# Expert products with the tokens stationary and the weights moving 512 columns wide, prompt tokens in fp32 on four column tiles

## The diff under test

The roles of the operands are swapped for the 128 sample tokens. The tokens (high or low part, 128 x 128 per block) are stationary and the split weights move 512 columns at a time, three matmuls per block of the contraction. A piece is now 512 columns of a weight matrix (2 MB), six pieces per expert, four raw buffers; a unit of splitting is a quarter of a piece with the same 1,024 elements per partition as a tile before. The 32 prompt tokens are no longer split: at the end of each piece they are stationary in fp32 on each of four column tiles of 32 and the raw fp32 weights move past them, 128 columns to a tile, so a raw buffer is free only when this product is done too. Results now have tokens on partitions. The output of the down product needs no transpose; the hidden activations are transposed by TensorE (five transposes for each half) and split again on ScalarE and VectorE. The loops over the experts are unrolled.

```diff
-    WIDTH = 2 * P
-    PIECES = 3 * D // WIDTH
-    RAW = PIECES // 2
-    FIRST_DOWN_PIECE = 2 * D // WIDTH
-    RING, BANKS = 12, 3
-    AHEAD = 10
-    DVE_AHEAD = 7
+    WIDTH = 512
+    G0, U0, G1, U1, D0, D1 = range(6)
+    PIECES = 6
+    UNITS = 4
+    QUADS = P // CAP_P
+    RAW, RING, BANKS = 4, 10, 3
+    AHEAD, DVE_AHEAD = 9, 7
...
-        w_hi = [st.sb(f"w_hi{i}", [P, KC, P], F32R) for i in range(RING)]
-        w_lo = [st.sb(f"w_lo{i}", [P, KC, P], F32R) for i in range(RING)]
+        w_hi = [st.sb(f"w_hi{i}", [P, 2, WIDTH], F32R) for i in range(RING)]
+        w_lo = [st.sb(f"w_lo{i}", [P, 2, WIDTH], F32R) for i in range(RING)]
...
-        xT = st.sb("xT", [P, KC, X_COLS], F32R)
-        hT = st.sb("hT", [P, KC, H_COLS], F32R)
-        g, gs, us = (st.sb(n, [P, 2, SLOTS]) for n in ("g", "gs", "us"))
-        yT = st.sb("yT", [P, 2, SLOTS])
+        x_hi, x_lo = st.sb("x_hi", [P, KC, CAP_S], F32R), st.sb("x_lo", [P, KC, CAP_S], F32R)
+        h_hi, h_lo = st.sb("h_hi", [P, KC, CAP_S], F32R), st.sb("h_lo", [P, KC, CAP_S], F32R)
+        xT_p, hT_p = st.sb("xT_p", [P, KC, CAP_P]), st.sb("hT_p", [P, KC, CAP_P])
+        gs, h = st.sb("gs", [P, WIDTH]), st.sb("h", [P, WIDTH])
+        gs_p, h_p = st.sb("gs_p", [P, P]), st.sb("h_p", [P, P])
         y_s, y_p = st.sb("y_s", [P, D]), st.sb("y_p", [CAP_P, D])
-        out = [st.ps(f"out{i}", [P, 512]) for i in range(BANKS)]
+        out = [st.ps(f"out{i}", [P, WIDTH]) for i in range(BANKS)]
...
+        prompt_bank = st.ps("prompt_bank", [P, 4, P])
+        out_p2, H_p = prompt_bank[:, 0:2, :], prompt_bank[:, 2, :]
+        H = st.ps("H", [P, 4, P])
         X = st.ps("X", [P, 3, 512])
-        Y = [st.ps(f"Y{b}", [P, 4, P]) for b in range(2)]
...
+        def sp_load(sp, q):
+            e, p = divmod(q, PIECES)
+            if q >= RAW:
+                last = UNITS * (q - RAW) + UNITS - 1
+                if lo_by_pool(last - 3) and not lo_by_pool(last):
+                    sp.wait_ge(*lo_done(AHEAD - 1))
+                sp.wait_ge(*lo_done(last))
+                sp.wait_ge(s["prompt_done"], q - RAW + 1)
+            w = w_d if is_down(p) else (w_g, w_u)[p % 2]
+            c = (p - D0 if is_down(p) else p // 2) * WIDTH
+            sp.dma_start(raw[q % RAW][:], w[e, :, c:c + WIDTH].rearrange("(k p) n -> p k n", p=P)).then_inc(loaded[q % RAW], 16)
...
+        def split_hi(act, u):
+            if u >= LAST:
+                return
+            src, q = unit(u)
+            if u >= RING:
+                act.wait_ge(s["unit_done"], u - RING + 1)
+            act.wait_ge(loaded[q % RAW], 16 * (q // RAW + 1))
+            nc.scalar.activation(w_hi[u % RING][:], src, ACT.Copy).then_inc(s["w_hi_ready"], 1)
...
-        def dve_yT(dve, e, d, first):
-            t = FIRST_DOWN + d
-            if d >= 2 or not first:
-                dve.wait_ge(s["y_turned"], KC * e + d - 1)
-            dve.wait_ge(s["tile_done"], TILES * e + t + 1 + CR)
-            nc.vector.tensor_reduce(yT[:, d % 2, :], halves(t), AX.X, ALU.add).then_inc(s["yT_ready"], 1)
...
+        def act_gate(act, e, pair):
+            n, q = 2 * e + pair, PIECES * e + 2 * pair
+            sample_done(act, q)
+            if n:
+                act.wait_ge(s["h_made"], n)
+                act.wait_ge(s["h_p_made"], n)
+            nc.scalar.activation(gs[:], out[q % BANKS][:], ACT.Silu).then_inc(s["gated"], 1)
+            act.wait_ge(s["prompt_done"], q + 1)
+            nc.scalar.activation(gs_p[:], out_p2[:, q % 2, :], ACT.Silu).then_inc(s["gated_p"], 1)
+        def dve_h(dve, e, pair):
+            n, q = 2 * e + pair, PIECES * e + 2 * pair + 1
+            sample_done(dve, q)
+            dve.wait_ge(s["gated"], n + 1)
+            if n:
+                dve.wait_ge(s["h_turned"], n)
+            nc.vector.tensor_tensor(h[:], out[q % BANKS][:], gs[:], ALU.mult).then_inc(s["h_made"], 1)
+            dve.wait_ge(s["prompt_done"], q + 1)
+            dve.wait_ge(s["gated_p"], n + 1)
+            nc.vector.tensor_tensor(h_p[:], out_p2[:, q % 2, :], gs_p[:], ALU.mult).then_inc(s["h_p_made"], 1)
+        def pe_turn_h(pe, e, pair):
+            n = 2 * e + pair
+            pe.wait_ge(s["h_made"], n + 1)
+            pe.wait_ge(s["h_p_made"], n + 1)
+            if n:
+                pe.wait_ge(s["h_lo_ready"], n)
+                pe.wait_ge(s["h_p_ready"], n)
+            for k in range(4):
+                nc.tensor.transpose(H[:, k, :], h[:, k * P:(k + 1) * P], C.ident[:])
+            nc.tensor.transpose(H_p, h_p[:], C.ident[:]).then_inc(s["h_turned"], 1)
+        def act_h(act, e, pair):
+            n = 2 * e + pair
+            act.wait_ge(s["h_turned"], n + 1)
+            nc.scalar.activation(h_hi[:, 4 * pair:4 * pair + 4, :], H[:], ACT.Copy).then_inc(s["h_hi_ready"], 1)
+        def dve_turned_h(dve, e, pair):
+            n, ks = 2 * e + pair, slice(4 * pair, 4 * pair + 4)
+            dve.wait_ge(s["h_turned"], n + 1)
+            nc.vector.tensor_copy(hT_p[:, ks, :], H_p.rearrange("p (k c) -> p k c", c=CAP_P)).then_inc(s["h_p_ready"], 1)
+            dve.wait_ge(s["h_hi_ready"], n + 1)
+            nc.vector.tensor_tensor(h_lo[:, ks, :], H[:], h_hi[:, ks, :].bitcast(F32), ALU.subtract).then_inc(s["h_lo_ready"], 1)
+        def act_y(act, e, d):
+            n, q = 2 * e + d, PIECES * e + D0 + d
+            sample_done(act, q)
+            if d == 0 and e:
                 act.wait_ge(s["added_s"], 16 * e)
                 act.wait_ge(s["added_p"], 16 * e)
-            c = slice(d * P, (d + 1) * P)
-            st.stand(act)
-            nc.scalar.activation(y_s[:, c], Y[d % 2][:, 0, :], ACT.Copy, scale=gate_s[:, bass.ds(e, 1)])
-            nc.scalar.activation(y_p[:, c], Y[d % 2][0:CAP_P, 1, :], ACT.Copy, scale=gate_p[:, bass.ds(e, 1)]).then_inc(s["y_moved"], 1)
+            nc.scalar.activation(y_s[:, d * WIDTH:(d + 1) * WIDTH], out[q % BANKS][:], ACT.Copy,
+                                 scale=gate_s[:, e:e + 1]).then_inc(s["y_s_moved"], 1)
+            act.wait_ge(s["prompt_done"], q + 1)
+            for j in range(QUADS):
+                rows, c = slice(j * CAP_P, (j + 1) * CAP_P), d * WIDTH + j * P
+                mv = nc.scalar.activation(y_p[:, c:c + P], out_p2[rows, q % 2, :], ACT.Copy, scale=gate_p[rows, e:e + 1])
+            mv.then_inc(s["y_p_moved"], 1)
...
-        def pe_turn_y(pe, e, d):
-            pe.wait_ge(s["yT_ready"], KC * e + d + 1)
-            pe.wait_ge(s["y_moved"], KC * e + d - 1 + CR)
-            nc.tensor.transpose(Y[d % 2][:, 0, :], yT[:, d % 2, 0:CAP_S], C.ident[:])
-            nc.tensor.transpose(Y[d % 2][0:CAP_P, 1, :], yT[:, d % 2, CAP_S:], C.ident[:]).then_inc(s["y_turned"], 1)
...
+        def pe_units(pe, e, p, i):
+            q = PIECES * e + p
+            u = UNITS * q + i
+            hi, lo = (h_hi, h_lo) if is_down(p) else (x_hi, x_lo)
+            pe.wait_ge(*lo_done(u))
+            if i == 0:
+                pe_bank_free(pe, q)
+            if is_down(p) and i % 2 == 0:
+                pe.wait_ge(s["h_lo_ready"], 2 * e + i // 2 + 1)
+            for k in (2 * i, 2 * i + 1):
+                a, b = w_hi[u % RING][:, k % 2, :], w_lo[u % RING][:, k % 2, :]
+                nc.tensor.matmul(out[q % BANKS][:], hi[:, k, :], a, start=(k == 0), stop=False)
+                nc.tensor.matmul(out[q % BANKS][:], lo[:, k, :], a, start=False, stop=False)
+                mm = nc.tensor.matmul(out[q % BANKS][:], hi[:, k, :], b, start=False, stop=(k == KC - 1))
+            mm.then_inc(s["unit_done"], 1)
+        def pe_prompt(pe, e, p):
+            q = PIECES * e + p
+            src = hT_p if is_down(p) else xT_p
+            pe_prompt_free(pe, q)
+            if p == G1:
+                pe.wait_ge(s["h_p_ready"], 2 * e + 1)
+            if is_down(p):
+                pe.wait_ge(s["h_p_ready"], 2 * e + 2)
+            else:
+                pe.wait_ge(s["x_p_ready"], 3 * (e + 1))
             for k in range(KC):
-                if t == FIRST_DOWN:
-                    pe.wait_ge(s["h_ready"], KC * e + k + 1 + CR)
-                nc.tensor.matmul(bank[:, 0:2 * SLOTS], w_hi[i][:, k, :], B[:, k, :], start=(k == 0), stop=False)
-                mm = nc.tensor.matmul(bank[:, SLOTS:2 * SLOTS], w_lo[i][:, k, :], B[:, k, 0:SLOTS], start=False,
-                                      stop=(k == KC - 1))
-            mm.then_inc(s["tile_done"], 1)
-        def pe_expert(pe, e, first, last):
-            for t in range(TILES):
-                if t == 0:
-                    pe.wait_ge(s["xT_lo"], 3 * (e + 1))
-                pe_tile(pe, e, t, xT if t < FIRST_DOWN else hT)
-                if t == 0 and not first:
-                    pe_turn_y(pe, e - 1, KC - 1)
-                if t > FIRST_DOWN:
-                    pe_turn_y(pe, e, t - FIRST_DOWN - 1)
-                if t == TURN_X and not last:
-                    pe_turn_x(pe, e + 1)
-            if last:
-                pe_turn_y(pe, e, KC - 1)
+                for j in range(QUADS):
```

(246 more changed lines are left out.)

51 lines of the change are left out of this document (5 added, 46 removed).

## What the kernel has to compute

```python
def expert_choice_ffn(x, w_r, w_g, w_u, w_d):
    ...
    C = CAPACITY_FACTOR * T // N_EXPERTS
    xt = x.reshape(T, D)
    aff = jax.nn.softmax(jnp.einsum('td,de->te', xt, w_r).astype(jnp.float32), axis=-1)
    gate, idx = lax.top_k(aff.T, C)
    xe = xt[idx]
    h = jax.nn.silu(jnp.einsum('ecd,edf->ecf', xe, w_g)) * jnp.einsum('ecd,edf->ecf', xe, w_u)
    ye = jnp.einsum('ecf,efd->ecd', h, w_d) * gate[..., None].astype(x.dtype)
    y = jnp.zeros_like(xt).at[idx.reshape(-1)].add(ye.reshape(-1, D))
```

## Where the time went without the edit

| what | value |
|---|---|
| median of three runs | 2794.54 us (2788.82 to 2800.02) |
| the profiled execution | 2791.37 us, span 2789.6 us, granted clock 0.949 |
| TensorE matmul busy over the span | 2527.8 us (91%) |
| VectorE, ScalarE busy over the span | 1466.3 us (53%), 1031.0 us (37%) |
| DMA over the span | 350.90 MB, mean 126 GB/s |
| weight loads of the experts | 192 issues of 1024 KB |

### One profiled run, no edit

One profiled execution on the slowest core, in us unless ns is written; L12 is line 12 of the kernel. 1 busy time (PEld: TensorE's weight loads), 2 busy tenths in 40 slices (PEclk: granted clock), 3 DMA queues, 4 the chain that ended last, 5 costly groups with the idle time before them and its releaser, 6 DMA issues. The chain is left out here.

```text
span 2789.6 us, 58463 instructions
## 1 busy us (share of the span) xinstructions
PE 2527.8 (91%) x23182; PEld 2466.0 (88%) x23182; DVE 1466.3 (53%) x2308; ACT 1031.0 (37%) x1665; POOL 436.1 (16%) x285
## 2 busy tenths in 40 slices
PE   5999799999999999999679969847999999999993
PEld 4999799999999999999669969827999999999993
DVE  4123310025745655555531121166898898898894
ACT  4222311123333333333221121234656655655653
POOL 1231311111111111111021122030110110110110
PEclk7999999999999999999889989968999999999997
DMA  3112322110110110111042332174898898898874
GB/s 113 31 37 75 129 65 72 41 55 25 42 41 17 46 37 17 49 34 33 2 151 68 102 141 98 65 245 154 254 279 259 256 280 257 258 276 259 260 237 168
DMA packets 332573, 350.90 MB, mean 126 GB/s; under 512 B 12048, under 2 KB 309008, under 8 KB 332432
## 3 DMA queue, kind: packets, MB, share of 16 engines
q1 hardware_dynamic: 326288, 327.79, 36.3%
q0 software_dynamic: 6144, 20.98, 3.5%
HBM read 301.54 MB, written 47.19 MB: 125 GB/s over the span
## 5 line engine op out<-in xcount | busy, mean ns | idle before, releaser
L1794 PE MATMUL ex_out<-ex_xT,ex_w_hi 128*128 128x320 f32 x2048 | 531.8, 347 | 2.3 <-DVE ex_xT L1632 2.3
L1795 PE MATMUL ex_out<-ex_xT,ex_w_lo 128*128 128x160 f32 x2048 | 483.4, 236 | 0.0
L1614 DVE TENSOR_TENSOR ex_w_lo<-ex_raw,ex_w_hi 128x1024 fp32r<-128x1024 f32 x374 | 454.8, 1216 | 0.5
L1608 ACT ACTIVATE ex_w_hi<-ex_raw 128x1024 fp32r<-128x1024 f32 x384 | 387.5, 1045 | 28.3 <-PE ex_out L1795 12.4
L1795 PEld LDWEIGHTS ex_out<-ex_xT,ex_w_lo 128*128 128x128 f32 x2048 | 391.8, 191 | 0.0
L1794 PEld LDWEIGHTS ex_out<-ex_xT,ex_w_hi 128*128 128x128 f32 x2048 | 385.1, 188 | 2.8 <-DVE ex_xT L1632 2.4
L1794 PE MATMUL ex_out<-ex_hT,ex_w_hi 128*128 128x320 f32 x1024 | 278.8, 351 | 0.2
L176 PE MATMUL hg_proj<-trunk_h_hi,hg_w_hi 128*128 128x320 f32 x768 | 251.2, 327 | 15.7 <-issue 15.7
L177 PE MATMUL hg_proj<-trunk_h_lo,hg_w_hi 128*128 128x320 f32 x768 | 243.4, 317 | 0.0
L178 PE MATMUL hg_proj<-trunk_h_hi,hg_w_lo 128*128 128x320 f32 x768 | 242.8, 316 | 0.0
L1795 PE MATMUL ex_out<-ex_hT,ex_w_lo 128*128 128x160 f32 x1024 | 241.6, 236 | 0.0
(11 more groups left out here) (320 smaller groups left out, 5901.3 us busy)
## 6 DMA issues: line engine op xcount, KB each, us to landing
ex_raw<-in_w_exp_gate_dram SPq DMA_DIRECT2D x64, 1024.0 KB, 5.8
ex_raw<-in_w_exp_up_dram SPq DMA_DIRECT2D x64, 1024.0 KB, 5.6
ex_raw<-in_w_exp_down_dram SPq DMA_DIRECT2D x64, 1024.0 KB, 6.6
trunk_w_raw<-in_w_in_dram SPq DMA_DIRECT2D x48, 512.0 KB, 4.2
hg_w_raw<-in_w_in_dram SPq DMA_DIRECT2D x16, 512.0 KB, 4.8
ya<-gm_ya SPq DMA_DIRECT2D x8, 640.0 KB, 3.4
m_a<-ma_m SPq DMA_DIRECT2D x8, 640.0 KB, 3.5
yb<-hg_Kt_b SPq DMA_DIRECT2D x8, 640.0 KB, 5.0
```

The costliest lines, as they stand in the source:

```text
L1608: nc.scalar.activation(w_hi[t % RING][:], raw[p % RAW][:, :, c:c + P], ACT.Copy).then_inc(s["w_hi_ready"], 1)
L1614: ops.tensor_tensor(w_lo[t % RING][:], raw[p % RAW][:, :, c:c + P], w_hi[t % RING][:].bitcast(F32), ALU.subtract).then_inc(lo_done(e, t)[0 ...
L1794: nc.tensor.matmul(bank[:, 0:2 * SLOTS], w_hi[i][:, k, :], B[:, k, :], start=(k == 0), stop=False)
L1795: mm = nc.tensor.matmul(bank[:, SLOTS:2 * SLOTS], w_lo[i][:, k, :], B[:, k, 0:SLOTS], start=False, stop=(k == KC - 1))
```

## A guess before measuring

The prediction took TensorE to bound the experts: its terms came to 49.3 us an expert against 52.4, and 16 x 3.1, about 50 us less, gave 2746 us, range 2700 to 2805.

## On the chip

The edit saved 1.3% of the run time.

The changed kernel takes 2756.4 us (median of four runs, 2751.21 to 2760.79) against 2791.68 us for the kernel before (four runs): ratio 0.987, 95% interval 0.9838 to 0.9902. It is 35 us faster; the forecast was 2746 us, 2700 to 2805. In the two profiled executions the experts take 840 us from the first product to the last before the change and 811 us after it, so most of the gain lies there; another 3 us come from an earlier start of the experts (1901.9 us in place of 1905.2), which differs as much between runs: in the kernel before with only one matmul of the experts narrowed it was 1901.2 us.

What follows compares the result with a forecast made beforehand.

Steps and rivals of the forecast that it cites:

- TensorE bounds the experts, 52.4 us: Experts before the change: TensorE busy for all of 200 us at full clock, 416 matmuls and 52.4 us an expert.
- 144 wide matmuls at 0.227 us, 32.7 us: Sample tokens, per expert: 144 matmuls of 512 columns at 0.227 us each, 32.7 us.
- The four column tiles run side by side, 10.8 us: Prompt tokens, per expert: four tiles side by side, 48 groups of 128 columns at 0.225 us, 10.8 us.
- Twelve changes at 0.15 us, 1.8 us: TensorE, per expert: twelve changes between whole array and column tiles at about 0.15 us each, 1.8 us.
- Transposes 3 us: TensorE, per expert: transposes of h and x take 3 us.
- Waits for the turned h before the second half of the down product, 1 us: TensorE, per expert: waits for the turned h before the down product's second half take 1 us.
- the strongest way to end slower: Later raw buffer release delays ScalarE's splits, queued with copies of h: 54 us an expert, about 2820 us in all.
- The sum: TensorE's terms per expert after the change: 49.3 us against 52.4, all of it on the path.
- The gain is capped by loading at 45 us of DMA: Weight loading, per expert: 0.86 of 52.4 is 45 us of DMA, which caps the gain.
- about 35 were forecast: VectorE, per expert: falls from 46 us to about 35, with 24 subtractions of 1.216 us and far fewer reductions.
- the 35 that the forecast read: ScalarE, per expert: stays near 35 us.
- the router's 1.68 ns a column: Router's fp32 products: eight of 256 columns are 16 instructions in 3.63 us, about 1.68 ns a column.

## Looking back

### Why the prediction was right, and where its steps missed

The forecast was 2746 us (2700 to 2805), faster, by about 50 us; the kernel came out at 2756 us, 35 us faster.

**The main cause.** TensorE was busy without a gap in the experts, and the change spends fewer of its microseconds on the same products, because the load of the next weights fits behind a wide matmul (it runs while the columns stream) and not behind a narrow one. Four neighbouring 320-column matmuls of the kernel before, from a stage ahead of the experts:

```profile
1244.70 0.31 PE L178 MATMUL hg_proj<-trunk_h_hi,hg_w_lo 128*128 128x320 f32 x1
1244.85 0.31 PE L176 MATMUL hg_proj<-trunk_h_hi,hg_w_hi 128*128 128x320 f32 x1
1245.00 0.31 PE L177 MATMUL hg_proj<-trunk_h_lo,hg_w_hi 128*128 128x320 f32 x1
1245.14 0.31 PE L178 MATMUL hg_proj<-trunk_h_hi,hg_w_lo 128*128 128x320 f32 x1
```

They start 0.147 us apart, and the changed kernel's matmuls of 512 columns 0.227 us: 0.080 us for 192 columns, 0.417 ns each, a column per cycle at 2.4 GHz. Before, a pair of matmuls with 320 and 160 columns took 0.256 us, although 480 columns are 0.200 us by this rate; with 96 of the columns taken away it still took 0.258 us. The 320-column matmul accounts for 0.147 us of the pair. The other 0.109 us are not the narrow matmul's columns (0.067 us for 160, 0.027 us for 64) but the load of the next weights that starts with it: the load after that one started 0.11 us later in both kernels.

For the 128 sample tokens both kernels stream 1,536 columns for one block of the contraction and 512 weight columns, 0.640 us. The block as a whole took 4 x 0.256 = 1.02 us before, and 3 x 0.227 + 1.88 / 8 = 0.92 us after, although the prompt tokens alone became dearer: 384 columns, 0.160 us, before, and 0.235 us on the column tiles after. Over an expert's 48 such blocks the gain is 5.2 us. Of it 1.2 us go to twelve changes to and from the column tiles and 2.0 us to a wait, and the transposes give 0.3 us back (2.9 us in place of the 3.2 us that 192 pairs left of 52.4 us); 2.3 us an expert remain.

The Trainium skill's page "TensorE: Matmul & The Clock Gate", section "LDWEIGHTS (loading the stationary operand)", says that a load's time follows the number of its columns, columns / 1.2 ns, an estimate of 107 ns for 128. The trace agrees for the loads of the split weights: 0.109 us, as worked out above. It does not for every load of 128 columns: the record of one lasts 187 ns here, that of a transpose's load 141 ns.

**Step by step, per expert.**

- "TensorE bounds the experts, 52.4 us": right. It was busy 200 of 200 us. Its own work fell to 48.1 us an expert by the terms below; the changed kernel showed 2.3 us of this 4.3, and 3.8 us (61 us in all) once the wait below was taken away.
- "144 wide matmuls at 0.227 us, 32.7 us": right to the third digit.
- "The four column tiles run side by side, 10.8 us": right in kind; 6 x 1.88 = 11.3 us. With the order of the loops exchanged, so that neighbours use the same tile, a product took 5.88 us in place of 1.88 and the kernel 3111.5 us. The Trainium skill's page "TensorEngine Tiling (Array Packing)", section "Key Properties", says that tiles load weights and multiply in parallel and that changing the tiling drains the engine; here the first is worth 3.1 times and the second costs about 0.1 us each way.
- "Twelve changes at 0.15 us, 1.8 us": 1.2 us. The row it was read from has 0.24 us in front of the column tiles where 0.147 is usual, so 0.09 us and not 0.15. This error and that of the column tiles nearly cancel (12.6 us forecast, 12.5 measured), which is luck. "Transposes 3 us": 2.9 us (two turns of h and one of x).
- "Waits for the turned h before the second half of the down product, 1 us": this step failed, in place, cause and size. At the place that the forecast named TensorE waited 1.4 us in twelve experts. The wait that counted was about 2 us an expert (24.4 us in twelve), ahead of the third prompt product, where the program lets TensorE wait for the copy of the turned prompt h. The chain is: a raw buffer is released only behind TensorE's prompt product, and the first down piece lands late; ScalarE's split of it waits 6.57 us, VectorE's low part 4.93 us, and the copy stands behind that low part in VectorE's queue. This was the mechanism named as the strongest way to end slower (a later release that delays the splits, which share a queue with the copies of h), though in VectorE's queue and not ScalarE's. With the low parts made six units ahead in place of seven the copy comes first, and the kernel takes 2730.2 us, 26 us less, with the loads as late as before. That the late release is what makes the piece late was not tested by itself.
- The sum: 32.7 + 11.3 + 1.2 + 2.9 + 2.0 = 50.1 us, and 50.0 is what the trace shows in one expert, from its turning of x to the next. The forecast had 49.3. The largest difference is the wait, 1.0 us over; all together are 0.8 us, and 16 x 0.8 us is 13 of the 15 us between the forecast gain and the measured one. The mean over 400 us is 50.5; these terms do not explain the other 0.4 us.
- "The gain is capped by loading at 45 us of DMA": the size was over by some 3 us. The queue that carries the weights moved the same 327.8 MB in 226,448 packets in place of 326,288, and its packets took 34.8% of 2756.7 us in place of 36.3% of 2789.6 us, 53 us less; DMA is 0.83 of 50.5, 42 us per expert. The cap was not reached at 50.5 us: with an eighth of the prompt product the kernel took 2678.9 us, 45 us an expert, at a DMA share of 0.90 to 0.92, with TensorE waiting 48.2 us in 600 ahead of the prompt product.

**What was not in the way.** VectorE fell to 65% of an expert, 33 us where about 35 were forecast. ScalarE did not fall: it had 121 of 200 us before, 32 us an expert and not the 35 that the forecast read, and has 62%, 31 us, after.

### What to carry to other kernels

Where the stationary operand changes with every matmul, put the operand with few columns there and let the long one stream: compare the distance of the matmuls' starts with their columns, and where it doesn't fall with fewer columns, look at when the loads of the weights start, as here they are what is being paid. When a buffer gets a second reader, look at which load it now releases later and at what else stands in the queue behind that load's first user; a small copy on the critical path belongs ahead of it. Matmuls on column tiles ran side by side here only when neighbours in the queue used different tiles.

### What the runs showed of the hardware that was not expected

- An fp32 matmul of 128 columns on a column tile, one after another, took 0.184 us (1.44 ns a column), less than the router's 1.68 ns a column led to expect; four side by side took 0.235 us.
- With weight rows of 2 KB in place of 1 KB the weight queue's packets took 53 us less in all for the same bytes, 5%. No run changed the length of the rows alone.
- With the low-weight matmul narrowed to 64 columns, the granted clock stayed at 0.50 for about the first 60 us of the experts, with TensorE busy throughout (85 matmuls in 20 us), and then rose to 1.00; in the kernel before it was at 1.00 within 10 us. That is half of TensorE's 2.4 GHz, and it cost this kernel some 29 us.

A window of that kernel, in the columns used above:

```profile
1940.00:1960.00 20.00, 20.00 (x85) 20.00 (x85) 11.62 (x21) 6.01 (x9) 0.00 (x0) 0.50 0.35 113
1980.00:2000.00 20.00, 20.00 (x161) 19.94 (x160) 17.53 (x27) 12.52 (x23) 6.88 (x8) 1.00 0.82 232
```

It was one run; whether the narrower matmul or chance kept the clock down stays open.
